# Folding the second half of a product with its Silu or sigmoid, and weight sums on GpSimd, in an eight-core layer pair

## What was changed

Tiles with a Silu or sigmoid are joined as well: ScalarE takes the first half with the bias and no function, VectorE adds the second half, and ScalarE applies the function in place (`curve`), a tile later in its order. What VectorE does with a zb tile is put in a function, `second_part`, and stands later in its order. The sums of the adaLN gate tiles go from VectorE to GpSimd, as a product over 2048 elements a partition and a tree of additions (1024, 512, 256, 128). Semaphores `curved` and `weights_summed` are new; one other (`x3_ss`) is merged into `ss_ready`.

```diff
+CURVE = {"zb": ACT.Silu, "gb": ACT.Sigmoid, "ga": ACT.Sigmoid, "o": ACT.Sigmoid, "z": ACT.Silu}
+CURVED = [tag in CURVE for tag, *_ in TILES]
-JOINED = [tag in ("u", "c", "b", "q", "k", "v", "pb", "pa", "out", "bk", "bv", "hi") for tag, *_ in TILES]
+JOINED = [tag in CURVE or tag in ("u", "c", "b", "q", "k", "v", "pb", "pa", "out", "bk", "bv", "hi") for tag, *_ in TILES]
...
@@ TensorE, summed_tile
-                pe.wait_ge(split, SPLIT_NO[n] + 1)
+                pe.wait_ge(weights_summed, SUM_NO[n] + 1)
...
@@ ScalarE
+            def curve(tag, i):
+
+                n = NO[tag, i]
+                act.wait_ge(joined, JOIN_NO[n] + 1)
+                fn(result_of(tag, i), result_of(tag, i), CURVE[tag]).then_inc(curved, 1)
...
             def take_summed(i):
                 slot("ada", i)
+                if i < 3 * KT - LATE_ADA:
+                    curve("zb", i - 2 * KT)
...
-                                       ("zb", cz_, ACT.Silu)):
+                                       ("zb", cz_, ACT.Identity)):
...
-                        take(gate, j, sgate[:, (used + j) % 3, :], ACT.Sigmoid, bias=col(bias, j))
+                        take(gate, j, sgate[:, (used + j) % 3, :], ACT.Identity, bias=col(bias, j))
                     if j:
                         slot(product, j - 1)
+                        if j < KT:
+                            curve(gate, j)
...
-                    if h and m == 0:
+                    if m:
+                        curve("o", 2 * h)
+                    elif h:
                         act.wait_ge(h_ready, h)
-                    take("o", 2 * h + m, mo[:, m, :], ACT.Sigmoid, bias=col("o", 2 * h + m))
+                    take("o", 2 * h + m, mo[:, m, :], ACT.Identity, bias=col("o", 2 * h + m))
                 slot("z", 2 * h)
+                curve("o", 2 * h + 1)
...
-                take("z", 2 * h, mz[:, 0, :], ACT.Silu, bias=col("z", 2 * h))
+                take("z", 2 * h, mz[:, 0, :], ACT.Identity, bias=col("z", 2 * h))
                 slot("z", 2 * h + 1)
-                take("z", 2 * h + 1, mz[:, 1, :], ACT.Silu, bias=col("z", 2 * h + 1))
+                curve("z", 2 * h)
+                take("z", 2 * h + 1, mz[:, 1, :], ACT.Identity, bias=col("z", 2 * h + 1))
...
@@ VectorE, prepare
-                    if SUMMED[m]:
-
-                        dve.wait_ge(landed[s], 16 * (USE[m] + 1))
-                        dve.wait_ge(tile_done, m - HI + 1)
-                        link(v.tensor_tensor(raw[s], raw[s], cact[:, :].unsqueeze(2).broadcast_to([P, KT, P]), ALU.mult))
-                        v.tensor_reduce(w_sum[m % HI], raw[s].rearrange("p k c -> p c k"), AX.X, ALU.add).then_inc(split, 1)
-                        split_to[0] = m + 1
-                        continue
...
+            def second_part(j):
+                taken("zb", j)
+                dve.wait_ge(conv_mixed, j + 1)
+                link(v.tensor_tensor(cy, cy, cb_, ALU.mult))
+                link(v.tensor_tensor(cy, cy, cz_, ALU.mult))
+                keep_split(branch_hi[:, j, :], branch_lo[:, j, :], cy).then_inc(conv_done, 1)
+                dve.wait_ge(conv_done, j + 1)
...
                 if j < KT - LATE_ADA:
                     prepare(NO["ada", 32 + j])
-                dve.wait_ge(conv_done, j + 1)
+                    second_part(j)
...
@@ GpSimd
+            def sum_of_weights(i):
+
+                m = NO["ada", i]
+                w = raw[SLOT[m]]
+                if m == NO["ada", 2 * KT]:
+                    pool.wait_ge(cond_ready, 1)
+                pool.wait_ge(landed[SLOT[m]], 16 * (USE[m] + 1))
+                link(nc.gpsimd.tensor_tensor(w, w, cact[:, :].unsqueeze(2).broadcast_to([P, KT, P]), ALU.mult))
+                for half in (8, 4, 2):
+                    link(nc.gpsimd.tensor_tensor(w[:, 0:half, :], w[:, 0:half, :], w[:, half:2 * half, :], ALU.add))
+                pool.wait_ge(tile_done, m - HI + 1)
+                nc.gpsimd.tensor_tensor(w_sum[m % HI], w[:, 0, :], w[:, 1, :], ALU.add).then_inc(weights_summed, 1)
+
+            for i in range(KT - LATE_ADA):
+                sum_of_weights(2 * KT + i)
             for h in range(HEADS):
                 pool.wait_ge(exp_done, h + 1)
                 causal(mE.rearrange("p (a t) -> p a t", t=P)[:, 0:3:2, :]).then_inc(causal_done, 1)
+            for i in range(KT - LATE_ADA, KT):
+                sum_of_weights(2 * KT + i)
```

More of the change, by code:

```diff
@@ L138 @@
 PLAIN = [kind == "plain" for *_, kind in TILES]
-SPLIT_NO = [n - sum(PLAIN[:n]) for n in range(NT + 1)]
-ROUND_NO = [SPLIT_NO[n] - sum(SUMMED[:n]) for n in range(NT + 1)]
+SPLIT_NO = [n - sum(PLAIN[:n]) - sum(SUMMED[:n]) for n in range(NT + 1)]
+SUM_NO = [sum(SUMMED[:n]) for n in range(NT + 1)]
 RAW, HI, BANKS = 5, 3, 4
-JOINED = [tag in ("u", "c", "b", "q", "k", "v", "pb", "pa", "out", "bk", "bv", "hi") for tag, *_ in TILES]
+CURVE = {"zb": ACT.Silu, "gb": ACT.Sigmoid, "ga": ACT.Sigmoid, "o": ACT.Sigmoid, "z": ACT.Silu}
+CURVED = [tag in CURVE for tag, *_ in TILES]
+CURVE_NO = [sum(CURVED[:n]) for n in range(NT + 1)]
+JOINED = [tag in CURVE or tag in ("u", "c", "b", "q", "k", "v", "pb", "pa", "out", "bk", "bv", "hi") for tag, *_ in TILES]
 JOIN_NO = [sum(JOINED[:n]) for n in range(NT + 1)]
@@ L354, in build @@
         tile_done, tile_evac, joined = sem("tile_done"), sem("tile_evac"), sem("joined")
+        weights_summed, curved = sem("weights_summed"), sem("curved")
         x_in, params_in, consts, masks_done = sem("x_in"), sem("params_in"), sem("consts"), sem("masks_done")
@@ L397, in build @@
         keys_in, final_in = sem("keys_in"), sem("final_in")
-        x3_ready, x3_sq, x3_summed, x3_ss, x3_rms, x3w_split, rms_col_ready = (
-            sem("x3_ready"), sem("x3_sq"), sem("x3_summed"), sem("x3_ss"), sem("x3_rms"), sem("x3w_split"),
+        x3_ready, x3_sq, x3_summed, x3_rms, x3w_split, rms_col_ready = (
+            sem("x3_ready"), sem("x3_sq"), sem("x3_summed"), sem("x3_rms"), sem("x3w_split"),
             sem("rms_col_ready"))
@@ L423, in cols, with result_of @@
             return par[:, COL[name]:COL[name] + n]
+        def result_of(tag, i):
+            return {"u": cu_, "c": cc_, "b": cb_, "zb": cz_, "q": mqk[:, 0, :], "k": mqk[:, 1, :], "o": mo[:, i % 2, :],
+                    "z": mz[:, i % 2, :], "gb": sgate[:, i % 3, :], "ga": sgate[:, (KT + i) % 3, :],
+                    "pb": ybranch[:, i % 2, :], "pa": ybranch[:, i % 2, :], "out": upd[:, i % 2, :],
+                    "bk": draw[:, 0, 3:T + 3], "bv": draw[:, 1 + i % 2, 3:T + 3]}[tag]
         def own_window(x):
@@ L828, in sums_of_x3 @@
                     ins = mm(banks[4][a * OWN:(a + 1) * OWN, OWN:OWN + 1], sum3, ones[:, 0:1], start=True, stop=True)
-                ins.then_inc(x3_ss, 1)
+                ins.then_inc(ss_ready, 1)
             def turn_hn3(g):
@@ L1029, in _ @@
                 for tag, dst, func in (("u", cu_, ACT.Identity), ("c", cc_, ACT.Identity), ("b", cb_, ACT.Identity),
-                                       ("zb", cz_, ACT.Silu)):
+                                       ("zb", cz_, ACT.Identity)):
                     slot(tag, j)
+                    if j > KT - LATE_ADA and tag == "u":
+                        curve("zb", j - 1)
                     if j and tag == "u":
@@ L1048, in gate_and_branch @@
                         slot(gate, j)
+                        if j == 0 and gate == "gb":
+                            curve("zb", KT - 1)
+                        if j == 1:
+                            curve(gate, 0)
                         if used + j >= 3:
                             act.wait_ge(branch_used, used + j - 2)
-                        take(gate, j, sgate[:, (used + j) % 3, :], ACT.Sigmoid, bias=col(bias, j))
+                        take(gate, j, sgate[:, (used + j) % 3, :], ACT.Identity, bias=col(bias, j))
                     if j:
                         slot(product, j - 1)
+                        if j < KT:
+                            curve(gate, j)
                         if used + j - 1 >= 2:
@@ L1073, in _ @@
                 if h:
+                    curve("z", 2 * h - 1)
                     head_root(h - 1)
@@ L1096, in _ @@
                     act.wait_ge(mlstm_done, h)
-                take("z", 2 * h, mz[:, 0, :], ACT.Silu, bias=col("z", 2 * h))
+                take("z", 2 * h, mz[:, 0, :], ACT.Identity, bias=col("z", 2 * h))
                 slot("z", 2 * h + 1)
-                take("z", 2 * h + 1, mz[:, 1, :], ACT.Silu, bias=col("z", 2 * h + 1))
+                curve("z", 2 * h)
+                take("z", 2 * h + 1, mz[:, 1, :], ACT.Identity, bias=col("z", 2 * h + 1))
             slot("ga", 0)
+            curve("z", 2 * HEADS - 1)
             head_root(HEADS - 1)
@@ L1270, in _ @@
             fn(sq3, x3, ACT.Square).then_inc(x3_sq, 1)
-            act.wait_ge(x3_ss, 1)
+            act.wait_ge(ss_ready, 2)
             fn(rms3, banks[4][:, 0:OWN], ACT.Sqrt, bias=eps_col[:, :], scale=1.0 / D)
@@ L1340, in join @@
```

(29 more changed lines are left out.)

## The computation

```python
mod = silu(c) @ w_ada + b_ada                       # adaLN: shift, scale, gate
shift, scale, gate = split(mod, 3)
h = rms_norm(x, norm1_w) * (1 + scale) + shift
proj = h @ w_in + b_in
(q, k, v, o, z_a, i_pre, f_pre, u, b_gate, c_gate, z_b, g_a, g_b) = split(proj)
h_a = mlstm_chunkwise(q, k, v, i_pre, f_pre)
h_a = rms_norm(sigmoid(o) * h_a, headnorm_w) * silu(z_a)
h_b = b_gate * causal_depthwise_conv(c_gate * u, conv_w)
merged = sigmoid(g_a) * (h_a @ w_proj_a) + sigmoid(g_b) * ((h_b * silu(z_b)) @ w_proj_b)
x = x + gate * (merged @ w_out)
# then rms_norm and a second block: HGRN2, gated delta rule, PEER experts
```

## The kernel as it stood

| what | value |
|---|---|
| time, median of 3 runs | 2101.95 us (2101.89 to 2102.82) |
| the profiled execution's own time | 2118.95 us |
| its span (slowest core, core 7) | 2117.2 us; the cores lie between 2088.8 and 2117.2 us |
| TensorE busy (matmul) | 1853.8 us, 88% |
| VectorE busy | 1388.5 us, 66% |
| ScalarE busy | 919.0 us, 43% |
| GpSimd busy | 149.2 us, 7% |
| granted clock of TensorE, mean of the core | 0.913 (core 7) to 0.940 (core 2) |
| the same from 180 to 300 us, from 300 to 1330 us, core 7 | 0.81, 1.00 |

### Its profile

How to read it: one execution, slowest core, us unless ns; L and a number is a source line. 1 busy time by engine, 2 the same in 40 slices (tenths; PEclk the granted TensorE clock), 3 DMA queues, 4 the chain that set the end, 5 groups by cost and what they waited for, 6 DMA issues and landing times.

```text
span 2117.2 us, 31072 instructions; the slowest of 8 cores (2088.8 to 2117.2 us)
## 1 busy us (share of the span) xinstructions
PE 1853.8 (88%) x13478; PEld 1682.5 (79%) x13478; DVE 1388.5 (66%) x1486; ACT 919.0 (43%) x1112; POOL 149.2 (7%) x113
## 2 busy tenths in 40 slices
PE   6999999999999999999999999978999988884002
PEld 5788998889999899999999999867898878884001
DVE  3667788876444455555556776677575667677786
ACT  4443334334433455554454435555656464540010
POOL 3000000000000000000000000000000000006672
PEclk9998889999999999999999999989999877898556
DMA  9975677655555444444445657533344256699998
GB/s 301 306 241 179 201 217 229 227 201 183 188 187 180 178 171 168 161 173 165 159 165 183 229 200 245 195 120 132 128 160 152 107 181 218 214 324 321 338 344 276
DMA packets 60585, 436.36 MB, mean 206 GB/s; under 512 B 6944, under 2 KB 7584, under 8 KB 7840
## 3 DMA queue, kind: packets, MB, share of 16 engines
q1 hardware_dynamic: 50256, 364.40, 50.2%
q0 software_dynamic: 9216, 67.11, 9.3%
q10 hardware_dynamic: 976, 2.85, 0.5%
HBM read 434.07 MB, written 0.26 MB: 205 GB/s over the span
## 4 chain that ended last, share of the span: by engine, by line
PE 74%; DVE 9%; DMA 7%; POOL 4%; ACT 4%; issue 2%; SPq 0%; POOLq 0%; ACTq 0%; DVEq 0%
PE bank L508 25%; PE bank L512 20%; PE bank L511 16%; DVE w_lo L1367 3%; POOL slots L2004 3%; PE bank L517 2%; ACT w_hi L910 2%; DMA slabs<-in_peer_v,slabs 2%; DMA slots<-in_peer_u,slabs 2%; PE bank L516 1%; PE bank L504 1%; POOL slabs L2004 1%; PE bank L775 1%; DMA slots<-in_w_ada 1%; PE bank L785 1%
## 5 line engine op out<-in xcount | busy, mean ns | idle before, releaser
L1367 DVE TENSOR_TENSOR w_lo<-slots,w_hi 128x2048 fp32r<-128x2048 f32 x295 | 673.5, 2290 | 377.1 <-ACT w_hi L910 374.1
L512 PE MATMUL bank<-h_pair,w_lo 128*128 128x256 f32 x3008 | 859.9, 286 | 0.0
L508 PE MATMUL bank<-h_pair,w_hi 128*128 128x512 f32 x1600 | 594.7, 413 | 22.7 <-DVE w_lo L1367 12.7
L512 PEld LDWEIGHTS bank<-h_pair,w_lo 128*128 128x128 f32 x3008 | 589.4, 196 | 0.3
L910 ACT ACTIVATE w_hi<-slots 128x2048 fp32r<-128x2048 f32 x295 | 562.9, 1908 | 30.0 <-DMA slots<-in_w_ada 20.1
L511 PE MATMUL bank<-h_pair,w_hi 128*128 128x256 f32 x2816 | 520.2, 286 | 0.0
L511 PEld LDWEIGHTS bank<-h_pair,w_hi 128*128 128x128 f32 x2816 | 442.7, 194 | 4.6 <-issue 2.7
L508 PEld LDWEIGHTS bank<-h_pair,w_hi 128*128 128x128 f32 x1600 | 314.7, 197 | 99.3 <-issue 15.9
L919 ACT ACTIVATE slabs<-bank,par 128x256 f32<-128x256 f32 x144 | 68.4, 475 | 407.5 <-PE bank L512 407.2
L508 PE MATMUL bank<-branch_pair,w_hi 128*128 128x512 f32 x512 | 180.8, 396 | 0.0
L880 PE MATMUL bank<-masks,ones 128*128 128x512 f32 x20 | 12.4, 772 | 162.0 <-DVE slabs L1935 162.0
(11 more groups left out here) (381 smaller groups left out, 2183.1 us busy)
## 6 DMA issues: line engine op xcount, KB each, us to landing
slots<-in_w_in SPq DMA_DIRECT2D x216, 1024.0 KB, 5.1
slots<-in_w_ada SPq DMA_DIRECT2D x48, 1024.0 KB, 8.2
slots<-in_w_out SPq DMA_DIRECT2D x26, 1024.0 KB, 6.0
slots<-in_w_pb SPq DMA_DIRECT2D x16, 1024.0 KB, 5.0
slots<-in_w_pa SPq DMA_DIRECT2D x16, 1024.0 KB, 5.0
slots<-in_w_query SPq DMA_DIRECT2D x10, 1024.0 KB, 17.1
slabs<-in_w_out SPq DMA_DIRECT2D x6, 1024.0 KB, 8.0
slabs<-in_w_query SPq DMA_DIRECT2D x6, 1024.0 KB, 16.9
```

The costliest lines, as they stand in the source:

```text
L508: mm(bank.rearrange("p (a t) -> p a t", a=2), wh, both[:, :, k, :], start=first, stop=False)
L512: ins = mm(bank[:, 0:T], wl, hi[:, k, :], start=False, stop=last)
L1367: v.tensor_tensor(w_lo[s][:, :, :], raw[s], w_hi[m % HI][:, :, :].bitcast(F32), ALU.subtract).then_inc(split, 1)
```

## On the chip

New time over old: 0.9967, so close to no change.

The changed kernel takes 2093.39 us (median) against 2101.93 us: a ratio of 0.9967, 95% interval 0.9954 to 0.9981. That is 8.5 us less, in the direction forecast and inside the range of 2072 to 2100 us, but under half of the 18 us that the sum gave (15 for shorter tiles, 3 for the moved weight sums).

The account below looks back on a forecast made before the run. TensorE was taken to bound the first block, with VectorE and ScalarE absorbing the added work. 2102 us less 15 for shorter tiles and 3 for moved weight sums gave 2084 us, between 2072 and 2100.

Parts of the forecast that it names:

- 15 for shorter tiles: 80 zb, gb, o, z and ga tiles go from two 256-column operands to one of 512: 16 us, perhaps 15.
- 3 for the moved weight sums: Conv stage adaLN gate tiles: moving sums to GpSimd can remove up to 8.6 us of TensorE waits; 3 us counted.
- TensorE sets the time, and that VectorE and ScalarE absorb the joins and the second pass: First block: TensorE busy all 406.00 us, VectorE 233.33, ScalarE 211.80, so 80 joins and 80 second-pass tiles should be absorbed.
- one wait of 0.72 us: TensorE's wait for VectorE's low part behind every conv-stage adaLN gate tile: 12 x 0.72 = 8.6 us at most.
- bound of 11.4 us for a whole sum on GpSimd: Conv stage: at 736 ns per 256 elements, 2048 + 1920 elements take at most 11.4 us in a 23.5 us period.
- The 1 us that the forecast took off the tiles' 16: Some zb tiles run at a granted clock of 0.81, not 1.00, so the tiles give perhaps 15 us.
- each of the 80 tiles gives 0.20 us: A tile with one 512-column operand takes 5.55 us, one with two of 256 takes 5.75: 80 x 0.20 = 16 us.
- The forecast's strongest rival: Conv stage: GpSimd passes keep VectorE from low parts, costing 11 us, or 22 with late weights, giving 2109 us; chance 0.12.

## Review

### Why the forecast had the direction right and the size wrong

The forecast was 2084 us: 2102, less 15 us for 80 tiles that get shorter by 0.20 us each, less 3 us for weight sums that leave VectorE. The kernel took 2093.39 us. In block one the forecast's 18.0 us came out as 9.1: 5.0 us are missing in the convolution stage, where the moved sums were to help, and 3.8 us in the tiles of the other stages.

**The main cause of the measured gain: tiles with a Silu or sigmoid have two products a slice and not three.** With the weight sums moved alone, the kernel took as long as before (ratio 1.0001, interval 0.9964 to 1.0039); with the tiles joined and the sums left on VectorE it took 0.9962 of it, with both 0.9967. Stages with newly joined tiles and no weight sums shrank: the heads from 406.5 to 400.0 us, the gb and pb stage from 181.9 to 179.6 us. The 64 tiles of gb, heads and ga did this. The 16 zb tiles of the convolution stage gave next to nothing by themselves: joined, and with the sums left on VectorE, a period was 23.53 us where it had been 23.58.

**That TensorE sets the time, and that VectorE and ScalarE absorb the joins and the second pass, was right in the heads.** There TensorE is busy in 377.00 of 377 us after the change, with VectorE at 231.85 and ScalarE at 209.37. It was not right for the whole first block: in the convolution stage TensorE already waited for VectorE once in each period.

**The step that failed, and the main cause of the missing half: moving the sums was forecast to gain 3 us and gained nothing, because of one place.** GpSimd's third sum ran together with a serial chain of short VectorE operations (the gate rows). Operations of 0.41 us took up to 2.71 us, the chain 13.0 us instead of 7.4, and TensorE stood 10.5 us behind it; from tile u 2 to u 3 the kernel needed 35.8 us instead of 27.5. Holding that one sum until the chain had ended brought this period down to 30.2 us and the convolution stage from 386.1 to 380.3 us, against 386.3 before any change: 6.0 us less, where the forecast had 5.2 for this stage. With the sums moved and no tile joined, the period was 34.9 us and the stage 387.1, so the joined tiles are not the cause. The forecast read one wait of 0.72 us, took it for that of every period, and did not look for the period that was different. Before the change the waits were 0.59 to 0.72 us in nine periods, and in the one from u 2 to u 3 TensorE waited 2.47 us and, on core 0, 1.76 us more at its end.

**The rest of the stage went better than forecast.** In the nine periods from u 3 to u 12 the wait is gone on six of eight cores (none over 0.45 us) and has become rare on cores 4 and 6 (a few of 0.4 to 0.8 us), and each period is 0.73 us shorter. With the sums moved and no tile joined it is 22.97 us, 0.61 us shorter, so most of it belongs to the sums: 5.5 us in nine periods, where the forecast had 3 in twelve. The forecast's bound of 11.4 us for a whole sum on GpSimd, from 736 ns for 256 elements, was close to what a sum took as it ran, 10.8 us on the mean with the time in which VectorE held it up. With nothing in its way it is 8.5 us: 3.61 us for the product of 2048 elements, and 2.40, 1.28, 0.73 and 0.46 us for the additions of 1024, 512, 256 and 128. The time for 2048 is not eight times that for 256: the additions alone grow by 1.67 us from 256 to 1024 elements, which makes 4.6 us at 2048 by estimate. That the product took still less may come from its broadcast operand; no run tests it.

**The price of the stop is more than the stop.** TensorE's granted clock around the stop of 10.55 us, in the window view of core 7, the second line only where it was lowered:

```profile
192.00:214.00 22.00, 11.45 (x52) 9.65 (x50) 16.03 (x18) 5.65 (x6) 7.75 (x5) 0.69 0.19 68
...
194.80:208.50 13.70, 5.54 (x17) 4.80 (x18) 12.85 (x16) 0.63 (x2) 5.03 (x4) 0.50 0.21 78
```

The same stretch on core 0 of the kernel before (the columns are TensorE, weight loads, VectorE, ScalarE, GpSimd, then the granted clock):

```profile
192.00:214.00 22.00, 17.77 (x116) 15.95 (x115) 21.51 (x24) 10.90 (x11) 0.00 (x0) 1.00 0.56 201
```

With a wait of 2.5 us the clock stayed at 1.00 on core 0 before; on core 2, with the same wait, it fell to 0.50 for 3.4 us. With one of 10.55 us it stood at 0.50, which is 1.2 GHz, for 13.7 us, and 5.5 us of these lay behind the stop, with TensorE at work: by estimate 2.7 us lost. With the sum held back, behind a wait of 4.9 us, a stretch of 22 us had a mean of 0.84. Of the 8.3 us more in that period some 8 us are the longer wait; the drop of the clock takes what the joined tile and the vanished wait of 1.76 us at the end of the period would have given.

The 1 us that the forecast took off the tiles' 16 for a granted clock of 0.81 had no ground in the other cores: from 180 to 300 us cores 0 to 5 of that execution had 0.99 to 1.00, and only cores 6 and 7 had 0.80 and 0.81.

**That each of the 80 tiles gives 0.20 us was the other step that was off.** At a granted clock of 1.00 a slice of a tile in halves takes 359.8 ns everywhere. A slice of a joined tile has two paces there, 346.7 and 353.3 ns. All 32 tiles of the gb and pb stage can have the same one, and in the heads it changes several times. The forecast took its tile from a fast one (5.55 us for 16 slices), and then 0.20 us is right; from a slow one it is 0.10 us. On the mean of all cores a tile of the heads' o and z gave 0.155 us, one of gb 0.144, one of ga 0.133.

That the heads gained 6.5 us and the forecast had 6.4 is therefore partly luck. By the paces in the traces the 32 tiles of o and z gave 5.0 us. The other 1.6 came from the 32 tiles of q, k and v, which the change leaves alone: they all had the slow pace before (353.4 ns a slice on the mean), and nearly half of them have the fast one after (350.3 ns). Two cores of the changed kernel in the same 50 us of the gb and pb stage, first core 1, then core 2 (TensorE, weight loads, VectorE, ScalarE, GpSimd, then the granted clock):

```profile
560.00:610.00 50.00, 50.00 (x285) 43.40 (x284) 25.76 (x24) 21.36 (x22) 0.00 (x0) 1.00 0.52 182
```

```profile
560.00:610.00 50.00, 50.00 (x290) 44.10 (x289) 26.72 (x24) 21.36 (x22) 0.00 (x0) 1.00 0.53 190
```

285 against 290 products in 50 us, both without a gap: that stage takes 180.9 us on the five cores with the slow pace and 177.5 us on the three with the fast one (181.9 before). In the ga and pa stage the gain was 1.8 us instead of 3.2, and the out tiles, which were joined before and which the diff leaves alone, went from 346.7 to 353.3 ns a slice on every core and lost 1.6 us. Putting the last ga tile back in halves gave an out stage of 83.2 us on three of eight cores, and so did, on five of eight, leaving it joined and putting the sums back on VectorE. By stages, the 3.2 us of gb, 6.4 of the heads and 3.2 of ga, 12.8 us in all, came out as 2.3 + 6.5 + 1.8 - 1.6 = 9.0 us. What chooses the pace is not shown by any run here.

**The forecast's strongest rival had the mechanism and the wrong place.** It let GpSimd keep VectorE from its low parts in every period, for 11 to 22 us in all. The blocking is real: with the sum held, a low part that met GpSimd's product took 5.36 us and not 2.29, and the mean of all low parts rose from 2290 to 2392 ns. In the regular periods there is slack for it: TensorE has almost no wait left there. The Trainium skill, "SBUF — State Buffer", section "Who interferes with whom", says that a VectorE instruction with two SBUF inputs and a GpSimd instruction that reads SBUF exclude each other for the whole instruction. This case agrees, with a 0.41 us operation that began at the start of a 3.61 us product and took 3.87 us.

### What to carry to other kernels

Work moved to GpSimd can hold up VectorE's operations, and a serial chain of short ones suffers most, as each link can wait for a whole pass (0.41 us became 3.87). Here this met operations with two SBUF operands and some with one, such as a cast, and not the joins, whose second operand lies in PSUM: look for such chains in the stretch in which the moved work will run, and start it before or after them. Multiply a saving over periods only after looking for the period that is not like the others. For differences of a few nanoseconds a slice, measure tiles of several stages and cores before multiplying by 80, and look at tiles that the change leaves alone.

### What the runs showed of the hardware

- GpSimd: a product of 128x2048 float32 with a broadcast operand took 3.61 us undisturbed; additions of 1024, 512, 256 and 128 elements a partition took at least 2.40, 1.28, 0.73 and 0.46 us.
- VectorE: operations on 8 partitions wait for GpSimd as those on 128 do (3.87 us for 0.41, 5.36 us for 2.29). Beside GpSimd's passes in the changed kernel a cast of 256 elements took 0.71 us and not 0.29, and a multiply by a column 0.72 us on the median and not 0.35; a join, with one operand in PSUM, took 0.42 us at most in 210 cases beside them, as elsewhere.
- TensorE: a slice of one product of 512 and one of 256 columns takes 346.7 or 353.3 ns at a granted clock of 1.00, and three of 256 columns take 359.8 ns. The pace is kept over up to 32 tiles in a row in the gb and pb stage, changes within the heads, and differs between cores that run the same program.
- TensorE's clock: it stood at 1.2 GHz for 13.7 us around a wait of 10.55 us, and behind a wait of 2.5 us for 3.4 us on one core and not at all on another.
